# Router logits, turned rows and sums of squares from un-normalised rows, within the out-projection

### Which function is being tuned?

```python
def rmsnorm(x, g):
    y = xf * lax.rsqrt(jnp.mean(xf * xf, axis=-1, keepdims=True) + EPS)
    return (y * g).astype(x.dtype)
...
x = x + o @ w_nsa_out
h = rmsnorm(x, norm_ffn[1])
logits = h @ w_router                      # 8 experts
top_v, top_i = lax.top_k(logits, 2)
wts = softmax(top_v)
for e in range(8):                         # gate: wts at the two chosen experts
    acc = acc + gate[..., e, None] * swiglu(h, wg[e], wu[e], wd[e])
x = x + acc
```

### What was edited?

While TensorE makes chunk c of the out-projection, VectorE adds chunk c-1 to xT and multiplies it by the norm's weights into a new tile, xw. After chunk c, TensorE makes from chunk c-1 its part of the router's logits, of the sum of squares and the turned rows. The out-projection uses three PSUM banks in place of four. The norm's factor per token (rs3) is made from the root by three transposes and a reciprocal of 88x3 numbers. It is applied to the difference of the two chosen logits, to the first expert's placement matrix, and, after the first gather, to the rows xn for the later experts. Three keep_clock calls change in length or go.

```diff
@@ TensorE
+            def after_out(c):
+
+                pe.wait_ge(xw_ready, c + 1)
+                if c == 0:
+                    pe.wait_ge(router_in, 16)
+                for j in range(NTC):
+                    last = mm(banks[0:TT, 7, NE * j:NE * (j + 1)], xw[:, c, j * TT:(j + 1) * TT], router[:, c, :],
+                              start=(c == 0 and j == 0), stop=(c == NC - 1), skip_group_check=True)
+                if c == NC - 1:
+                    last.then_inc(lg_ps, 1)
+                pe.wait_ge(sq_ready, NC * 3 + c + 1)
+                last = mm(banks[:, 0, 0:T], ones, sq[:, c], start=(c == 0), stop=(c == NC - 1))
+                if c == NC - 1:
+                    last.then_inc(ms_ready, 1)
+                if c == 4:
+                    pe.wait_ge(xn_act, 3)
+                for j in range(NTC):
+                    last = tr(banks[0:TT, 1 + j, (c % 4) * P:(c % 4 + 1) * P], xw[:, c, j * TT:(j + 1) * TT], ident)
+                if c % 4 == 3:
+                    last.then_inc(xn_ps, 1)
+
             for c in range(NC):
-                if c >= 4:
-                    pe.wait_ge(wo_added, c - 3)
+                if c >= 3:
+                    pe.wait_ge(wo_added, c - 2)
                 for m in range(8):
                     a, g = divmod(m, GQA)
-                    last = mm(banks[:, 4 + c % 4, 0:T],
+                    last = mm(banks[:, 4 + c % 3, 0:T],
                               slot_view((O_TILE0 + a) % NSLOT, "down")[:, g, c * P:(c + 1) * P], hT[:, m],
                               start=(m == 0), stop=(m == 7))
                 last.then_inc(wo_ps, 1)
-            norm_sums(3)
-            pe.wait_ge(wo_added, 7)
-            keep_clock(5, 6)
-
-
-            for c in range(NC):
-                h_chunk(3, c)
-            pe.wait_ge(router_in, 16)
+                if c:
+                    after_out(c - 1)
+            after_out(NC - 1)
+            pe.wait_ge(rms_ready, 4)
             for j in range(NTC):
-                for c in range(NC):
-                    last = mm(banks[0:TT, 6, NE * j:NE * (j + 1)], hT[:, c, j * TT:(j + 1) * TT], router[:, c, :],
-                              start=(c == 0), stop=(c == NC - 1))
-            last.then_inc(lg_ps, 1)
-            for w in range(6):
-                j, hf = divmod(w, 2)
-                for c in range(4):
-                    last = tr(banks[0:TT, w, c * P:(c + 1) * P], hT[:, 4 * hf + c, j * TT:(j + 1) * TT], ident)
-                last.then_inc(xn_ps, 1)
-
-            keep_clock(2, 7)
+                last = tr(banks[0:TT, 0, j * P:(j + 1) * P], rms[:, j * TT:(j + 1) * TT], ident)
+            last.then_inc(rt_ps, 1)
+
+            keep_clock(2, 4)
             pe.wait_ge(sel_ready, 1)
...
-            keep_clock(4, 7)
-            pe.wait_ge(xn_act, 3)
-            pe.wait_ge(xn_dve, 3)
+            keep_clock(2, 4)
+            pe.wait_ge(xn_act, 5)
+            pe.wait_ge(xn_dve, 1)
             pe.wait_ge(P_ready, 1)
             gather(ITEM_TILES[0])
-            keep_clock(3, 7)
             mm(banks[:, 7, :], ones, cst[:, 0:512], start=True, stop=True).then_inc(so_ps, NC)
...
+                pe.wait_ge(xn_norm, NTC)
                 pe.wait_ge(P_ready, i + 2)
                 gather(after)
@@ ScalarE
-            norm(3, wo_added)
-            for w in range(0, 6, 2):
-                act.wait_ge(xn_ps, w + 1)
-                nc.scalar.copy(xn[0:TT, w // 2, 0:512], banks[0:TT, w, :]).then_inc(xn_act, 1)
+            def rows_out(hf, j):
+
+                nc.scalar.copy(xn[0:TT, j, 512 * hf:512 * (hf + 1)], banks[0:TT, 1 + j, :]).then_inc(xn_act, 1)
+
+            for c in range(NC):
+                act.wait_ge(wo_added, c + 1)
+                fn(sq[:, c], xT[:, c], ACT.Square).then_inc(sq_ready, 1)
+                if c == 5:
+                    act.wait_ge(xn_ps, 1)
+                    for j in range(NTC):
+                        rows_out(0, j)
+            act.wait_ge(ms_ready, 4)
+            fn(rms[:, :], banks[:, 0, 0:T], ACT.Sqrt, bias=eps[:, 0:1], scale=1.0 / D).then_inc(rms_ready, 1)
+            act.wait_ge(xn_ps, 2)
+            for j in range(2):
+                rows_out(1, j)
             act.wait_ge(top_gap, 1)
@@ VectorE
-                tt(xT[:, c], banks[:, 4 + c % 4, 0:T], xT[:, c], ALU.add).then_inc(wo_added, 1)
-            dve.wait_ge(wo_added, NC)
-            norm(3, V_FFN1)
+                tt(xT[:, c], banks[:, 4 + c % 3, 0:T], xT[:, c], ALU.add).then_inc(wo_added, 1)
+                dve.wait_ge(wo_added, c + 1)
+                ts(xw[:, c], xT[:, c], vecT[:, V_FFN1, c:c + 1], None, ALU.mult).then_inc(xw_ready, 1)
...
-            tt(top[:, 6:9], top[:, 3:6], top[:, 0:3], ALU.subtract).then_inc(top_gap, 1)
+            step(tt(top[:, 6:9], top[:, 3:6], top[:, 0:3], ALU.subtract))
             V.tensor_copy(sel[R], sel[R]).then_inc(sel_ready, 1)
-            for w in range(1, 6, 2):
-                dve.wait_ge(xn_ps, w + 1)
-                V.tensor_copy(xn[0:TT, w // 2, 512:1024], banks[0:TT, w, :]).then_inc(xn_dve, 1)
+            dve.wait_ge(rt_ps, 1)
+            step(V.reciprocal(rs3[R, :], banks[R, 0, 0:NTC * P].rearrange("p (j x) -> p j x", j=NTC)[:, :, 0]))
+            step.settle()
+            tt(top[:, 6:9], top[:, 6:9], rs3[R, :], ALU.mult).then_inc(top_gap, 1)
+            dve.wait_ge(xn_ps, 2)
+            V.tensor_copy(xn[0:TT, 2, 512:1024], banks[0:TT, 3, :]).then_inc(xn_dve, 1)
...
-            places(0, ITEM_TILES[0])
+            for j in range(NTC):
+                last = ts(Pm[R, j, 0:CT * ITEM_TILES[0]], K("iota_s", TT)[:, 0:CT * ITEM_TILES[0]], posc[R, j, 0:1], rs3[R, j:j + 1],
+                          ALU.is_equal, ALU.mult)
+            last.then_inc(P_ready, 1)
...
+            dve.wait_ge(xe_ps, 1)
+            for j in range(NTC):
+                ts(xn[R, j], xn[R, j], rs3[R, j:j + 1], None, ALU.mult).then_inc(xn_norm, 1)
```

More of the change, by code:

```diff
@@ L290, in build @@
         yout = yout_f.rearrange("p (j d) -> p j d", j=3)
+        xw = arena[:, 5184:5184 + NC * T].rearrange("p (c t) -> p c t", c=NC)
+        rs3 = sb("rs3", [P, NTC])
         items = sb("items", [1, MAXI + 1], I32)
@@ L331, in build @@
         od_nat, odt_ps = sem("od_nat"), sem("odt_ps")
+        xw_ready, rt_ps, rs_ready, xn_norm = sem("xw_ready"), sem("rt_ps"), sem("rs_ready"), sem("xn_norm")
         ident_in = sem("ident_in")
@@ L1139, in _ @@
                 if j == 0:
-                    h_chunk(4, 4 * hf + 3)
+                    h_chunk(3, 4 * hf + 3)
                 for c in range(4):
@@ L1671, in _ @@
             dve.wait_ge(lg_ps, 1)
-            step(V.tensor_copy(lg[R], banks[R, 6, 0:NTC * NE].rearrange("p (j e) -> p j e", j=NTC)))
+            step(V.tensor_copy(lg[R], banks[R, 7, 0:NTC * NE].rearrange("p (j e) -> p j e", j=NTC)))
             step.settle()
```

### What did one profiled run look like?

The page is one execution under the profiler, slowest core; times in us unless marked ns, Lnnn a source line. Parts: engine busy times, 40 slices in busy tenths (PEclk is TensorE's granted clock), DMA queues, the critical chain, the costliest instruction groups (busy, mean ns, idle before and its releaser), DMA issues.

```text
span 1615.4 us, 40455 instructions
## 1 busy us (share of the span) xinstructions
PE 1548.5 (96%) x18291; PEld 1037.8 (64%) x18291; DVE 332.4 (21%) x811; ACT 221.8 (14%) x554; POOL 12.6 (1%) x26
## 2 busy tenths in 40 slices
PE   6999999999998999999988999979999989999998
PEld 4887787787874667555655556536556555556555
DVE  4212222223146853100100100101001001001002
ACT  2100000001034641100101001101011100001002
POOL 1000000000000000000000000000000000000000
PEclk9999999999999999999999999988999999999999
DMA  9478665445326755399999999999999999998960
GB/s 340 153 292 299 235 235 198 176 151 180 105 94 199 179 204 201 141 388 384 333 395 392 394 392 394 382 396 391 388 387 355 385 395 392 393 392 315 386 241 28
DMA packets 212205, 471.58 MB, mean 292 GB/s; under 512 B 9306, under 2 KB 35082, under 8 KB 211769
## 3 DMA queue, kind: packets, MB, share of 16 engines
q1 hardware_dynamic: 211105, 466.81, 78.6%
q0 software_dynamic: 928, 2.18, 0.4%
HBM read 466.16 MB, written 11.63 MB: 296 GB/s over the span
## 4 chain that ended last, share of the span: by engine, by line
PE 85%; DMA 6%; SPq 4%; DVE 3%; ACT 1%; issue 1%; DVEq 0%; ACTq 0%
PE banks L1058 29%; PE banks L1091 13%; PE banks L665 12%; PE banks L681 6%; DMA ring<-in_w_moe_up 6%; PE banks L728 5%; SPq L499 4%; PE banks L1018 3%; PE banks L980 2%; PE banks L809 2%; PE banks L929 1%; PE banks L580 1%; PE banks L646 1%; PE banks L1069 1%; PE banks L1106 1%; PE banks L873 1%
## 5 line engine op out<-in xcount | busy, mean ns | idle before, releaser
L1058 PE MATMUL banks<-ring,arena 128*32 128x256 f32 x9408 | 537.9, 388 | 28.5 <-DMA ring<-in_w_moe_up 27.5
L1058 PEld LDWEIGHTS banks<-ring,arena 128*32 128x32 f32 x9408 | 303.4, 112 | 244.5 <-DMA ring<-in_w_moe_up 31.8
L1091 PE MATMUL banks<-ring,arena 128*32 128x256 f32 x4704 | 267.9, 383 | 0.0
L1091 PEld LDWEIGHTS banks<-ring,arena 128*32 128x32 f32 x4704 | 151.9, 111 | 104.6 <-issue 4.4
L665 PE MATMUL banks<-hT,ring 128*128 128x264 f32 x896 | 202.5, 387 | 0.6 <-DVE hT L1325 0.6
L665 PEld LDWEIGHTS banks<-hT,ring 128*128 128x128 f32 x896 | 169.3, 190 | 38.1 <-issue 5.5
L1787 DVE TENSOR_TENSOR arena<-arena,banks 64x256 f32<-64x256 f32 x56 | 23.8, 424 | 768.1 <-ACT arena L1288 768.1
L681 PE MATMUL banks<-arena,ring 128*128 128x264 f32 x448 | 101.5, 388 | 0.0
L681 PEld LDWEIGHTS banks<-arena,ring 128*128 128x128 f32 x448 | 84.7, 190 | 19.1 <-issue 5.0
L1287 ACT ACTIVATE arena<-banks 64x256 f32<-64x256 f32 x56 | 21.0, 375 | 530.4 <-PE banks L1058 530.4
L728 PE MATMUL banks<-hT,ring 128*128 128x264 f32 x256 | 59.0, 394 | 3.1 <-DVE hT L1325 3.1
(11 more groups left out here) (284 smaller groups left out, 942.7 us busy)
## 6 DMA issues: line engine op xcount, KB each, us to landing
ring<-in_w_moe_gate SPq DMA_DIRECT2D x56, 2048.0 KB, 18.6
ring<-in_w_moe_up SPq DMA_DIRECT2D x56, 2048.0 KB, 14.2
ring<-in_w_moe_down SPq DMA_DIRECT2D x56, 2048.0 KB, 18.6
arena<-in_cache_kv SPq DMA_DIRECT2D x64, 256.0 KB, 7.5
ring<-in_cache_kv SPq DMA_DIRECT2D x128, 128.0 KB, 2.1
ring<-in_w_ffn_gate SPq DMA_DIRECT2D x7, 2048.0 KB, 13.0
ring<-in_w_ffn_up SPq DMA_DIRECT2D x7, 2048.0 KB, 12.3
ring<-in_w_ffn_down SPq DMA_DIRECT2D x7, 2048.0 KB, 14.5
```

The costliest lines, as they stand in the source:

```text
L1058: last = mm(banks[rows, 2 * kind + g % 2, at], xe[:, c, CT * t:CT * (t + 1)], (wg, wu)[kind][:, c, 256 * h:256 * (h + 1)], start=(c == 0 a ...
L1091: last = mm(banks[CT * q:CT * (q + 1), 4 + place // 2, 256 * (place % 2):256 * (place % 2 + 1)], hidden(g, s, t), w[:, s, 256 * h:256 * (h ...
```

### What were the times without the change?

| | |
|---|---|
| time, median of 3 runs | 1616.45 us (1613.81 to 1617.6) |
| profiled execution | 1617.19 us, span 1615.4 us |
| TensorE busy | 1548.5 us (96%) |
| VectorE, ScalarE busy | 332.4 us (21%), 221.8 us (14%) |
| mean granted TensorE clock | 0.973 |
| HBM read | 466.16 MB, 296 GB/s over the span |
| out-projection (L980) in the chain of waits | 28.72 us from 591.65 us |
| first expert matmul (L1058) | 655.28 us |

### Faster or slower?

Run time went down by 0.65%.

The change made the kernel faster by 0.65%: 1605.31 us (median of 4 runs, 1604.45 to 1607.02) against 1616.35 us (1613.81 to 1617.6), a ratio of 0.9935 with a 95% interval of 0.9918 to 0.9952. (The ratio isn't the quotient of the two medians, which differ by 11.04 us.) The profiled executions have spans of 1603.6 and 1615.4 us.

The account below looks back on a forecast made before the run. One serial chain of 35.0 us, from out-projection to first expert, with nothing beside it to hide a gain. Against it 10 + 1.7 + 16 us: about 7 us gained, less 1 for the clock, giving 1610.3 us (1606 to 1615.5).

Parts of the forecast that it names:

- An earlier first expert shifts the whole tail: Weight DMA, later saturated (share 1.04): its stream begins when the first expert's first group frees a slot, so all shifts.
- The price of the added passes: Inside the out-projection: added router passes, transposes and passes of the ones take some 11 us, 10 before the last projection ends.
- three terms: Added in the out-projection: 48 router passes and 24 transposes at up to 0.116 us, 16 passes of the ones at 0.224.
- The stall at chunk 4: In front of chunk 4's transposes: TensorE stalls once for three ScalarE copies of 0.58 us, about 1.7 us.
- One more microsecond for the clock behind the stall: At the out-projection's stall: 1 us taken off the gain for a clock that falls once more.
- 16 us behind the out-projection: Out-projection to first expert: 2 us to logits, 7.5 to the first placement matrix, 5.3 of gather, 1 to the expert.
- The thinned tail lets the clock fall: Gather and first expert: fewer clock-keeping matmuls lower the clock, giving back up to 5 + 5 us, ending near 1620 us.

### Why the prediction missed on the low side

The forecast was 1610.3 us, from 1606 to 1615.5; the time was 1605.31. Direction and mechanism were right, but the gain was 11.0 us in place of 6: the work added to the out-projection was priced too high.

**The main cause.** The one serial stretch between the out-projection and the first expert became 10.15 us shorter (63.70 to 53.55 us), and nothing gave it back. It has three parts.

- About 4 us are dummy matmuls that TensorE no longer runs around the gather. With five of them taken out of the kernel before and nothing else changed, the stretch shrank by 4.17 us; put back into the changed kernel, they cost 3.6 us.
- About 3 us are the clock. With the old order kept, and the 1.74 us that TensorE waited ahead of the router filled with two more dummy matmuls, the clock stayed at 1.00 and the stretch shrank by 3.25 us. The changed kernel gets this part by its order: that wait is gone.
- The other 3.1 us, by the traces, belong to working from un-normalised rows: the logits no longer wait for root, reciprocal and normalised rows, and VectorE copies fewer turned rows in the chain.

With the order of work untouched, the five matmuls taken out and the two put in, the stretch was 56.63 us and the kernel took 1608.72 us, 7.5 us of the 11. With the new order and the five matmuls put back it took 1608.82 us, 7.1 us less than the kernel before. The two overlap in the clock's part. That the work stands between the projection's chunks brought nothing: with all of it moved behind the last chunk the kernel took 1603.11 us.

**An earlier first expert shifts the whole tail: right.** The load into the first freed slot was issued 9.2 us earlier (665.91 to 656.73 us), and the span ended 11.8 us earlier. Between the two, the out-projection began 0.9 us later after the change, which makes 10.15 us into 9.2; the first expert's second group gave 1.7 us (12.18 us before, at a mean clock of 0.86; 10.50 after, at 1.00), and the rest under 1 us. Whether the 1.7 us belong to the change isn't shown: that group took 12.18 us in all four traces with the old order, and 10.50, 10.50 and 12.18 in the three with the new one, the last with the work moved behind the projection.

**The price of the added passes: the step that failed.** The prediction took router passes and transposes at up to 0.116 us, from a block of 5.55 us for 48, and had 10 us of added work before the last projection pass. (Its three terms make 11.9 us in all, not 11.) That block had run at a mean granted clock of 0.67. With TensorE's 1.74 us of waiting ahead of it filled, it took 3.90 us at a clock of 1.00, or 0.081 a pass. Placed in sixes between other matmuls the passes took 0.067 us, and the transposes 0.11 (0.33/3). The sums went the other way, 0.55 us for two passes in place of 0.45. A chunk's work was 1.28 us, where the predicted prices give 1.5; and six chunks' work, not seven's, stands before the last projection pass, so 7.7 us and not 10. With the stall, out-projection and added work took 38.20 us, not 40.4: 2.2 us of the miss, about 1.3 by the price and 1 by the count.

**The stall at chunk 4: right.** 1.7 us were expected, and TensorE sat idle for 1.61. The copies took 1.56 us; ScalarE began them 4.5 us after the banks were full (615.71 to 620.22 us), behind the square of a later chunk.

**One more microsecond for the clock behind the stall: not in this trace.** After the change, the clock stayed at 1.00 and the next chunk took 3.56 us. In the trace of the changed kernel with dummy matmuls put back further on, the same code up to that point, it did fall: the transposes took 0.87 us in place of 0.53 and the next chunk 4.85, together 1.6 us more. So the risk was real and its size somewhat low; that the profiled execution after didn't pay it is luck, worth 1 us of the miss.

**16 us behind the out-projection: nearly right.** From the end of the projection to the first expert it took 15.35 us (1.69 to the logits, 7.00 to the placement matrix, 0.14, 5.58 of gather, 0.94 to the expert), 0.65 us less. With the 2.2 and 1 us above this makes 3.85 of the 5 us by which the forecast was too high; the rest, about 1 us, lies outside the stretch, where the times gained 0.9 us more than the 10.15.

**The thinned tail lets the clock fall: it didn't.** The clock was 1.00 in the gather and the first expert's first group. With five dummy matmuls taken out around the gather in the old order, the gather took 5.42 us and the group 10.61, against 5.33 and 10.54 with them, at a clock of 1.00.

### What carries over to other kernels?

A price read from a block of matmuls holds for the clock of that block: look at the granted clock of the row before multiplying its mean, above all where a wait stands ahead of it. Dummy matmuls that hold the clock are work like any other in TensorE's queue; compare the time at which the next real operand is ready with the time at which the engine gets to it (here 2.04 us late ahead of the gather), and place fillers only in waits that exist (here 1.74 us ahead of the router). Work moved into a stage whose engine is already full isn't hidden there; what this change gained by its order came from dropping a wait, and with it the fall of the clock behind it, not from the place between the chunks.

### What did the runs show of the hardware?

A short wait can cost more behind it than in itself. In the kernel before, TensorE idled for 1.74 us, and the clock fell only about two microseconds after matmuls had begun again, and stayed at half, the lower level of 1.2 GHz, for over six. With that wait filled by two more dummy matmuls and nothing else changed, it stayed at 1.00, and the stretch up to the first expert was 3.25 us shorter. By the microsecond (columns as in the tables by stretch above), of the kernel before:

```profile
630.00:631.00 1.00, 1.00 (x14) 1.00 (x14) 0.00 (x0) 0.00 (x0) 0.00 (x0) 1.00 1.06 391
631.00:632.00 1.00, 1.00 (x15) 1.00 (x14) 0.00 (x0) 0.00 (x0) 0.00 (x0) 0.92 1.04 385
632.00:633.00 1.00, 1.00 (x8) 1.00 (x9) 0.00 (x0) 0.00 (x0) 0.00 (x0) 0.50 0.85 311
...
637.00:638.00 1.00, 1.00 (x7) 0.92 (x6) 0.83 (x6) 0.04 (x1) 0.00 (x0) 0.50 0.00 0
638.00:639.00 1.00, 1.00 (x8) 0.95 (x7) 0.93 (x5) 0.58 (x1) 0.00 (x0) 0.67 0.00 0
```

The same idle time isn't always followed by a fall: behind the stall of 1.61 us the chunk took 3.56 us in one trace and 4.85 in another of the same instructions. The first expert's second group, behind a wait of 2.3 us, took 10.50 us in two traces of the new order and 12.18 in a third; behind one of 2.5 us, in the old order, it took 12.18 in all four. The Trainium skill, in TensorE: Matmul & The Clock Gate, Part 1, says that the gate knows only a half and a full rate, and that how many matmuls run at the half rate as a kernel starts differs between runs of one kernel. The traces agree on the rates: 0.50 and 1.00 are the levels here, and values between them are means over a change. The two traces of the stall show such a difference late in a kernel. What decides in which execution the clock falls is left open.
